# NSA attention: query tiles in rounds of a late and an early one instead of in ascending order

## The diff under test

Query tiles come in the order 15, 0, 14, 1, ..., 8, 7; `s` is the place in this order and `nsa_order[s]` the tile. A round holds the places 2r (late) and 2r + 1 (early). Within it the sums of both tiles and groups alternate, and the compressed sums are those of the next round. The turn of a place is bound to a position in the list (`turn_after`); it transposes the output of place s - 4, where it was tile i - 2, so there are 20 turns instead of 18. `otok` goes from 2 to 4 buffers, `oc` from 6 to 8, `tmpS` and `tmpW` from 2 to 4 each. Which key tiles are visited, and each instruction on them, stay as they were.

```diff
+        nsa_order = [t for r in range(8) for t in (15 - r, r)]
+
         nsa_tiles = []
         nsums = itertools.count()
 
-        def add_branch(kind, i, blocks):
+        turn_after = []
+
+        def add_sum(kind, s, g):
+            if s >= 16:
+                return
+            i = nsa_order[s]
+            blocks = range(1) if kind == "cmp" else range(max(0, i - 4), i + 1) if kind == "win" else range(i + 1)
             biased = [j for j in blocks if kind != "cmp" and (i - j < 2 or (kind == "win" and i - j == 4))]
             plain = [j for j in blocks if j not in biased]
             blocks = [j for two in itertools.zip_longest(biased, plain) for j in two if j is not None]
+            o = next(nsums)
+            for j in blocks:
+                nsa_tiles.append((kind, s, g, j, j == blocks[0], j == blocks[-1], o))
+
+        for s in range(2):
             for g in range(2):
-                o = next(nsums)
-                for j in blocks:
-                    nsa_tiles.append((kind, i, g, j, j == blocks[0], j == blocks[-1], o))
-
-        for i in range(-2, 16):
-            if i >= 0:
-                add_branch("win", i, range(max(0, i - 4), i + 1))
-            if i + 2 < 16:
-                add_branch("cmp", i + 2, range(1))
-            if i >= 0:
-                add_branch("sel", i, range(i + 1))
+                add_sum("cmp", s, g)
+        for r in range(8):
+            late, early = 2 * r, 2 * r + 1
+            add_sum("win", early, 0)
+            add_sum("win", late, 0)
+            add_sum("cmp", late + 2, 0)
+            add_sum("win", early, 1)
+            add_sum("cmp", late + 2, 1)
+            add_sum("win", late, 1)
+            if r == 0:
+                turn_after += [len(nsa_tiles) // 2 - 4, len(nsa_tiles) // 2 - 3]
+            add_sum("sel", early, 0)
+            turn_after.append(len(nsa_tiles) // 2 + 4)
+            add_sum("sel", late, 0)
+            add_sum("cmp", early + 2, 0)
+            add_sum("sel", early, 1)
+            add_sum("cmp", early + 2, 1)
+            turn_after.append(len(nsa_tiles) // 2 + 3)
+            add_sum("sel", late, 1)
         n_nsa = len(nsa_tiles)
         n_pairs = n_nsa // 2
-        assert n_nsa == 2 * n_pairs
-        nsa_last = {(kind, i, g): t for t, (kind, i, g, j, first, last, o) in enumerate(nsa_tiles)}
-
-        turn_after = [0] + [nsa_last["win", i - 1, 1] // 2 for i in range(1, 17)]
-        turn_at = {p: i for i, p in enumerate(turn_after)}
+        assert n_nsa == 2 * n_pairs and len(turn_after) == 18
+        turn_at = {p: s for s, p in enumerate(turn_after)}
+
+        win_pos = {sg: n for n, sg in enumerate((s, g) for kind, s, g, j, first, last, o in nsa_tiles if kind == "win" and last)}
+        sel_pos = {sg: n for n, sg in enumerate((s, g) for kind, s, g, j, first, last, o in nsa_tiles if kind == "sel" and last)}
...
-                otok = [sb(st, "otok%d" % i, [128, 512]) for i in range(2)]
-                oc = [sb(st, "oc%d" % i, [128, 256], F32) for i in range(6)]
-                tmpS = [sb(st, "tmpS%d" % i, [128, 256], F32) for i in range(2)]
-                tmpW = [sb(st, "tmpW%d" % i, [128, 256], F32) for i in range(2)]
+                otok = [sb(st, "otok%d" % i, [128, 512]) for i in range(4)]
+                oc = [sb(st, "oc%d" % i, [128, 256], F32) for i in range(8)]
+                tmpS = [[sb(st, "tmpS%d%d" % (i, g), [128, 256], F32) for g in range(2)] for i in range(2)]
+                tmpW = [[sb(st, "tmpW%d%d" % (i, g), [128, 256], F32) for g in range(2)] for i in range(2)]
...
-                                if kind != "cmp" and turn_after[i] <= p - 3:
-                                    pe.wait_ge(s_take.h, s_take.at(i + 1))
+                                assert kind != "sel" or turn_after[s] <= p - 3
+                                if kind != "cmp" and turn_after[s] <= p - 3:
+                                    pe.wait_ge(s_take.h, s_take.at(s + 1))
...
-                        def turn(i):
-                            pe.wait_ge(s_take.h, s_take.at(i))
-                            if i >= 2:
-                                pe.wait_ge(s_otok.h, s_otok.at(2 * i - 2))
+                        def turn(s):
+                            pe.wait_ge(s_take.h, s_take.at(s))
+                            if s >= 4:
+                                pe.wait_ge(s_otok.h, s_otok.at(max(sel_pos[s - 4, 0], sel_pos[s - 4, 1]) + 1))
                                 for c in range(4):
-                                    m = pe.transpose(psb(7)[:, 512 + c * 128:512 + (c + 1) * 128], otok[i % 2][:, c * 128:(c + 1) * 128], ident)
-                            if i < 16:
-                                pe.wait_ge(s_sel.h, s_sel.at(2 * i + 2))
-                                m = pe.transpose(psb(7)[:, 0:128], sel[i % 2][:, :], ident)
+                                    m = pe.transpose(psb(7)[:, 512 + c * 128:512 + (c + 1) * 128], otok[s % 4][:, c * 128:(c + 1) * 128], ident)
+                            if s < 16:
+                                pe.wait_ge(s_sel.h, s_sel.at(2 * s + 2))
+                                m = pe.transpose(psb(7)[:, 0:128], sel[s % 2][:, :], ident)
                             m.then_inc(s_tr.h, 1)
...
+                        def after_main(kind, s, g, o):
+                            br, tm, s_tm = (1, tmpS[s % 2][g], s_tmS) if kind == "sel" else (2, tmpW[s % 2][g], s_tmW)
+                            Ov, w4b = weights_of(o, 65, br, s, g)
+                            if s >= 2:
+                                if kind == "sel":
+                                    dve.wait_ge(s_otok.h, s_otok.at(sel_pos[s - 2, g] + 1))
+                                else:
+                                    dve.wait_ge(s_pad.h, s_pad.at(sel_pos[s - 2, g] + 1))
                             done(dve.tensor_tensor(tm[:, :].rearrange("p (r d) -> p r d", r=4), Ov[:, :, 0:64], w4b, ALU.mult))
                             dve.sem_inc(s_Of.h, 1)
                             dve.sem_inc(s_tm.h, 1)
 
-                        def take(i):
-                            dve.wait_ge(s_tr.h, s_tr.at(i + 1))
-                            if i < 16:
+                        def take(s):
+                            dve.wait_ge(s_tr.h, s_tr.at(s + 1))
+                            if s < 16:
                                 for g in range(2):
-                                    m = dve.tensor_copy(T["Qa"][g][rows_n[g], i, :, :], psb(7)[rows_n[g], 0:128].unsqueeze(1).to_broadcast([32, 4, 128]))
-                            if i >= 2:
-                                m = dve.tensor_copy(oT[:, 0:4, (i - 2) * 128:(i - 1) * 128], psb(7)[:, 512:1024].rearrange("p (c t) -> p c t", c=4))
+                                    m = dve.tensor_copy(T["Qa"][g][rows_n[g], nsa_order[s], :, :], psb(7)[rows_n[g], 0:128].unsqueeze(1).to_broadcast([32, 4, 128]))
+                            if s >= 4:
+                                i = nsa_order[s - 4]
+                                m = dve.tensor_copy(oT[:, 0:4, i * 128:(i + 1) * 128], psb(7)[:, 512:1024].rearrange("p (c t) -> p c t", c=4))
                             m.then_inc(s_take.h, 1)
...
-                        for n in range(32):
-                            i, g = n // 2, n % 2
+                        for s, g in sel_pos:
+                            n = 2 * s + g
+                            m = sel_pos[s, g]
                             pool.wait_ge(s_cmpo.h, s_cmpo.at(n + 1))
-                            pool.wait_ge(s_tmW.h, s_tmW.at(n + 1))
-                            pool.tensor_tensor(oc[n % 6][:, :], oc[n % 6][:, :], tmpW[g][:, :], ALU.add).then_inc(s_pad.h, 1)
-                            pool.wait_ge(s_pad.h, s_pad.at(n + 1))
-                            pool.wait_ge(s_tmS.h, s_tmS.at(n + 1))
-                            if g == 0:
-                                pool.wait_ge(s_tr.h, s_tr.at(i + 1))
-                            pool.tensor_tensor(otok[i % 2][:, g * 256:(g + 1) * 256], oc[n % 6][:, :], tmpS[g][:, :], ALU.add).then_inc(s_otok.h, 1)
+                            pool.wait_ge(s_tmW.h, s_tmW.at(win_pos[s, g] + 1))
+                            pool.tensor_tensor(oc[n % 8][:, :], oc[n % 8][:, :], tmpW[s % 2][g][:, :], ALU.add).then_inc(s_pad.h, 1)
+                            pool.wait_ge(s_pad.h, s_pad.at(m + 1))
+                            pool.wait_ge(s_tmS.h, s_tmS.at(m + 1))
+                            if s >= 4:
+                                pool.wait_ge(s_tr.h, s_tr.at(s + 1))
+                            pool.tensor_tensor(otok[s % 4][:, g * 256:(g + 1) * 256], oc[n % 8][:, :], tmpS[s % 2][g][:, :], ALU.add).then_inc(s_otok.h, 1)
```

## The program it belongs to

```python
# compressed: one softmax over 127 compressed keys; its probabilities choose blocks
p_c = masked_softmax(qa @ kc + dist_bias, dist_c >= 0);  o_cmp = p_c @ vc
imp = p_c summed over the 4 heads of a group, and per 64-key block
imp = where(block <= current, imp + 1e4 * forced, -1e30)
sel_idx = top_k(imp, 8)
# for each block of 128 queries
o_slc = masked_softmax(q @ k[sel_idx] + bias, dist >= 0) @ v[sel_idx]
o_win = masked_softmax(q @ k[last 512] + bias, 0 <= dist < 512) @ v[last 512]
o_nsa = g0 * o_cmp + g1 * o_slc + g2 * o_win
```

## The kernel as it stood

| what | value |
|---|---|
| three runs | 3982.56, 3986.92, 4185.28 us |
| profiled execution: time, span | 3990.65, 3989.1 us |
| TensorE / ScalarE / VectorE busy, whole span | 87% / 36% / 30% |
| NSA attention stages, first and last exponential | 679.8 and 2942.7 us |
| exponentials in both (L951) | 444, 1022 ns each, 437.6 us |
| ScalarE idle ahead of them | 137.2 us |
| first stage: first score matmul, last copy of the output ends | 677.3, 971.3 us |

### Its profile

How to read it: one execution, slowest core, us unless ns; L and a number is a source line. 1 busy time by engine, 2 the same in 40 slices (tenths; PEclk the granted TensorE clock), 3 DMA queues, 4 the chain that set the end, 5 groups by cost and what they waited for, 6 DMA issues and landing times. The chain is left out here.

```text
span 3989.1 us, 60948 instructions; the slowest of 8 cores (3947.7 to 3989.1 us)
## 1 busy us (share of the span) xinstructions
PE 3471.8 (87%) x21466; PEld 1719.1 (43%) x21466; DVE 1205.9 (30%) x2548; ACT 1454.1 (36%) x2174; POOL 394.5 (10%) x477
## 2 busy tenths in 40 slices
PE   6988987787987896999969999867888879879999
PEld 3443434454453343444434444344544534334444
DVE  2231244652411222232121422536433122222221
ACT  2121134687684112111021311437877921121110
POOL 1100020113000121000000000202120012100000
PEclk9999997899998998999989999879999989989999
DMA  9686244000002438554264342200000033374342
GB/s 203 98 212 95 64 117 68 2 2 26 12 2 96 136 119 198 97 179 79 70 199 76 116 75 74 77 2 2 2 32 7 2 131 126 124 201 78 120 77 69
DMA packets 86884, 345.29 MB, mean 87 GB/s; under 512 B 10328, under 2 KB 11640, under 8 KB 84016
## 3 DMA queue, kind: packets, MB, share of 16 engines
q0 software_dynamic: 33888, 137.20, 19.8%
q1 hardware_dynamic: 43488, 170.64, 12.8%
q10 hardware_dynamic: 9216, 33.56, 2.1%
HBM read 398.52 MB, written 78.66 MB: 120 GB/s over the span
## 5 line engine op out<-in xcount | busy, mean ns | idle before, releaser
L505 PE MATMUL ps<-xnT,wgu 128*128 128x512 bf16 x2816 | 676.4, 384 | 36.4 <-DMA wgu<-wup 20.4
L509 PE MATMUL ps<-xnT,wgu 128*128 128x512 bf16 x2816 | 668.4, 380 | 1.4 <-DVE hT L439 1.4
L533 PE MATMUL ps<-wd,hT 128*128 128x512 bf16 x2816 | 617.2, 380 | 0.0
L383 ACT ACTIVATE sg<-ps 128x512 f32<-128x512 f32 x352 | 210.0, 597 | 1018.5 <-PE ps L505 997.6
L439 DVE TENSOR_TENSOR hT<-ps,sg 128x512 bf16<-128x512 f32 x352 | 243.0, 691 | 959.2 <-PE ps L509 954.1
L951 ACT ACTIVATE Pt<-ps 128x1024 bf16<-128x1024 f32 x444 | 437.6, 1022 | 137.2 <-PE ps L920 54.9
L505 PEld LDWEIGHTS ps<-xnT,wgu 128*128 128x128 bf16 x2816 | 276.5, 99 | 373.5 <-issue 51.7
L509 PEld LDWEIGHTS ps<-xnT,wgu 128*128 128x128 bf16 x2816 | 276.4, 98 | 338.8 <-issue 10.8
L533 PEld LDWEIGHTS ps<-wd,hT 128*128 128x128 bf16 x2816 | 274.4, 98 | 323.9 <-issue 2.1
L1239 ACT ACTIVATE Pt<-ps 128x1024 bf16<-128x1024 f32 (+1 forms) x320 | 268.5, 893 | 37.0 <-PE ps L1194 23.7
L345 POOL DMA_DIRECT2D wgu<-wup x176 | 93.2, 530 | 1645.2 <-PE ps L509 1530.8
(11 more groups left out here) (184 smaller groups left out, 3647.9 us busy)
## 6 DMA issues: line engine op xcount, KB each, us to landing
wgu<-wup POOLq DMA_DIRECT2D x176, 512.0 KB, 5.3
gm<-winG_b SPq DMA_DIRECT2D x64, 512.0 KB, 3.8
xa<-x SPq DMA_DIRECT2D x32, 512.0 KB, 12.0
xb<-x SPq DMA_DIRECT2D x32, 512.0 KB, 4.2
x1s<-xb ACTq DMA_DIRECT2D x32, 512.0 KB, 2.7
xr<-x1s SPq DMA_DIRECT2D x32, 512.0 KB, 4.7
x1s<-xr POOLq DMA_DIRECT2D x32, 512.0 KB, 4.4
xa<-x1s SPq DMA_DIRECT2D x32, 512.0 KB, 9.8
```

Of the source, the lines that this page charges most:

```text
L383: act.activation(sg[n % 2][:, :], ps[n % 2][:, :], AF.Silu).then_inc(s_sg.h, 1)
L505: i = pe.matmul(ps[n % 2][:, :], wgu[u][:, 0, k, :], xT[:, k, :], start=(k == 0), stop=(k == 7))
L509: i = pe.matmul(ps[2 + n % 2][:, :], wgu[u][:, 1, k, :], xT[:, k, :], start=(k == 0), stop=(k == 7))
L533: i = pe.matmul(ps[4 + dh][:, :], hT[:, c, t * 128:(t + 1) * 128], wd[:, c, dh * 512:(dh + 1) * 512], start=(c == 0), stop=(c == NCH - 1))
```

## Expected

ScalarE was taken to bound most of each NSA stage: 24 us start, 234 us of pairs, 8 us clock, 4 us waits and 5 us tail make 275 us, 19 less; twice that gives 3949 us from 3987, range 3920 to 3974.

## Measured

Slower: a run takes 0.89% more time than it did.

The change made the kernel slower: 1.0089 times the time before, with a 95% interval of 1.0070 to 1.0107, some 35 us. The runs took 4018.46 and 4024.82 us, against 3982.56, 3983.17 and 3986.92 us before. In some runs of every kernel the cores of one die or of both show a lower clock and take longer, and all times and ratios here leave these out, but the profiled run of after, 4105.68 us, is such a one.

The account below looks back on a forecast made before the run.

Parts of the forecast that it names:

- The early tiles of the old order: Early in an NSA stage, VectorE's chain bounds: 29 pairs take the first 73 us, and ScalarE works 29 us of them.
- the 1.10 that was assumed for all: NSA stage behind its start: 213 pairs of key tiles at 1.10 us each, 234 us.
- the term of about 4 us a stage for short sums in a row: NSA stage: about 4 us where short sums come in a row and the three banks or a turn wait for VectorE.
- the balance: Each round of a late and an early tile: 25 to 29 pairs against 25 us of VectorE, so ScalarE mostly bounds, with little slack.
- The clock: Early in an NSA stage: about 8 us, as the clock is still 0.50 to 0.81 when dense pairs begin.
- The start: Start of an NSA stage: four compressed chains, then window sums ahead of the first take, about 24 us, in which 9 pairs pass.
- The strongest way to slower: NSA stage: 16 runs of short sums each hold TensorE 4 us, thinner start keeps clock at 0.50 for 40 us more; 4005 us.

## Afterwards

### Why the prediction was wrong

The forecast was 3949 us, a gain of 38 us, and the kernel became 0.89% slower instead, some 35 us.

**The cause.** In each round but the last the change transposes the second selection, that of the next round's early tile, three pairs of key tiles behind the compressed sum that it comes from. VectorE is not ready by then. Around that place four sums end close together, two compressed and two selected; in the middle of the first stage TensorE finished them in about 3 us (833.3 to 836.3 us in the trace), and VectorE, which takes them in order, needed 9.5 us (833.4 to 842.9 us). In the later rounds the early tile's selected sum is longer, the four end further apart, and the last wait is the shortest. So TensorE stood in the turn seven times in the first stage of core 0, for 1.4 to 2.9 us, 17.8 us in all, and 36.5 us in both stages. It issues nothing behind the turn while it stands, so ScalarE ran dry. With this turn three pairs later and nothing else changed, the waits for the selection are gone in the first stage (0.2 us is left in both) and the kernel takes 3967.9 us, 0.9946 of the kernel before, against 1.0089: 57 us over both stages. That number turned a gain into a loss.

**What was right.** The early tiles of the old order do leave ScalarE idle, and spreading them helps: with the turn moved, the first stage on core 0 has 56.2 us of idle ScalarE, against 69.0 us before and 85.1 us with the change as made. Away from the second turn a round ran at 1.04 us a pair, better than the 1.10 that was assumed for all. The added buffers change nothing: alone in the old order they gave 1.0002 of the time before.

**The step that failed** was the term of about 4 us a stage for short sums in a row, in which "the three banks or a turn wait for VectorE". It was off by a factor of 7: moving the turn gave back 28.5 us a stage (268 to 239.5 us for the same 210 exponentials). I had compared VectorE's work with ScalarE's over a whole round, 25 us against 25 to 29 pairs, and taken the balance as proof that next to nobody waits. Two compressed chains of 2.99 us and two others of 1.31 us are 8.6 us at least, while the turn was put three pairs, 3.3 us, behind the last of the four sums, some 6.4 us behind the first of them in the trace. The selection also needs the whole chain of its sum, not only the part after which the bank is free; banks were not the problem (behind the start of a stage, 6.4 us of waits with the change, 8.0 us before).

**The clock** was given 8 us, and only at the start. In fact the granted clock fell to half behind each of the seven waits, and the mean behind the start was 0.93 where it had been 1.00. Its price is modest: with the same waits filled by idle matmuls the clock stayed at 1.00 and the kernel took 4013.5 us, 1.0061, 11 us less; by the length of the stages in the traces, 303.0 and 295.6 us, it was 15 us. The other 42 to 46 of the 57 us are the wait, which itself sums to 36.5 us on core 0, and what follows from it. I had put 30 to 35 us on the clock before these runs, too much. The Trainium skill, "TensorE: Matmul & The Clock Gate", Part 1, describes the gate as throttled by default and released by activity; this trace agrees, with 0.72 in the 12 us around a turn with a wait of 2.88 us, and 1.00 over the whole stage behind its start when the waits are filled.

**The start** was given 24 us for 9 pairs. It had 8 in 23 us, and the ninth exponential began only 28 us into the stage. (The profile counts the load of ScalarE's table with the exponentials. For the same reason the kernel before had 28 pairs in its first 73 us, and not 29.) What I had not counted is that the takes of the first two places stand in VectorE's queue behind the window and compressed chains; ScalarE waited 8.6 and 5.3 us for them, so the first 39 us hold only 13 exponentials. All variants of the changed kernel have this start. With the 8 us for the clock, though, the forecast comes near it: 24 + 4 x 1.10 + 8 = 36.4 us for these 13 pairs, 2.6 us short. The larger part of what is left lies behind the start, where the kernel with the later turn took 239.5 us for 209 pairs, 1.15 us each, and the forecast's 209 x 1.10 + 4 us are 233.9 us, 5.6 us short. Over two stages these are 16 of the 19 us by which even that kernel, at 3967.9 us, stays above the forecast. Why a pair takes 1.15 us there was not tried.

**The strongest way to slower** that the forecast named, runs of short sums that hold TensorE for 4 us and a thin start that keeps the clock low, came near in kind, and at 4005 us stayed below what was measured. TensorE was held once in each round but the last, at the turn, for 1.4 to 2.9 us, because the sums in a row held the selection up. The start did not keep the clock low for longer (half clock until about 38 us into the stage, against 45 us before).

### What to carry to other kernels

When an in-order engine must consume something made by a chain on another engine, place the consumer by the queue of that other engine, with the work that ends at the same time ahead of it, and not by the distance to the producer's input. Balanced work over a round says only that no engine is short of time; whether it waits is decided by the tightest stretch, here four chains of 8.6 us against the 6.4 us from the end of their first sum to the consumer. Moving the consumer later is cheap to try, but what waits for the consumer comes nearer: here, with the turn six pairs behind its sum, the longest wait for its copy was 2.8 us, against 1.4 us at three pairs.

### What the runs showed of the hardware

Short waits of TensorE were followed by stretches at half the clock, 3 to 6 us long. All seven waits for the selection were, six of 2.2 to 2.9 us and one of 1.4 us with another of 1.4 us close behind it: after the wait of 2.88 us a 512-column matmul took 0.63 us instead of 0.38, and the next two exponentials came 0.7 us late each. With the turn one pair later, when these waits were 0.5 to 2.0 us, three of seven stretches were left, behind waits of 2.00, 1.97 and 2.54 us (0.98 behind the start instead of 0.93), and with 20 idle matmuls of 256 columns in the wait none (1.00). Waits of 1.91 and 1.79 us in the same run were followed by no half clock.

The half clock cost little in a stage that ScalarE bounds. Taking it away fully behind the start gave 11 to 15 us of some 4020. With the later turn, at 0.99 of the clock, TensorE is busy for 205 of 239.5 us, so it has time to spare there.
